# The down weights of the experts issued from ScalarE's queue instead of SyncE's

## What was changed

The two down loads of a pair leave SyncE's program and enter ACT's. For the first pair ACT issues both behind its stores of the normalised rows; for each later pair it issues them when it has seen the down matmuls of the pair before end, ahead of its copy of that pair's results. Gate and up loads stay with SyncE, which no longer waits for `down_done` or, before the first pair, for `ssd_stored`.

```diff
@@ SyncE
             for s in range(RING):
                 sp.wait_ge(S("out_done"), 4 * (s + 1))
                 for q in range(2):
                     load_half(0, s // 2, s % 2, q)
-            load_dn(0, 0)
-            sp.wait_ge(S("ssd_stored"), 16 * 4)
-            load_dn(0, 1)
             for i in range(1, NPAIR):
                 for q in range(2):
                     sp.wait_ge(S("gu_used"), 2 * i - 1 + q)
                     for h in range(2):
                         for w in range(2):
                             load_half(i, h, w, q)
-                sp.wait_ge(S("down_done"), 2 * i)
-                for h in range(2):
-                    load_dn(i, h)
@@ ScalarE
+            def load_dn(i, h):
+                act.dma_start(dn[h], down[2 * i + h]).then_inc(S("dn_landed"), 16)
...
             act.dma_start(h2_dram[0:TP].rearrange("(j p) d -> p j d", p=P), hn[:, 0:2, :]).then_inc(S("h2_stored"), 16)
             act.dma_start(h2_dram[TP:T], hn[0:TS, 2, :]).then_inc(S("h2_stored"), 16)
+            act.wait_ge(S("ssd_stored"), 16 * 4)
+            for h in range(2):
+                load_dn(0, h)
 
             for i in range(NPAIR):
                 act.wait_ge(S("gu_used"), 2 * i + 2)
...
                 s.activation(sg, psum[:, 0, 0:CW], ACT.Silu).then_inc(S("gate_silu"), 1)
                 act.wait_ge(S("down_done"), 2 * i + 2)
+                if i + 1 < NPAIR:
+                    for h in range(2):
+                        load_dn(i + 1, h)
                 if i:
                     act.wait_ge(S("y_stored"), 16 * i)
                 s.activation(ys[:, 1024:2048], psum[:, 3:5, :].rearrange("p b n -> p (b n)"), ACT.Copy)\
```

More of the change, by code:

```diff
@@ L356, in _ @@
             gate, up = (a[f"w_exp_{x}"][0].rearrange("e (p k) n -> e p (k n)", p=P) for x in ("gate", "up"))
-            down = a["w_exp_down"][0].rearrange("e (k p) n -> e p k n", p=P)
             def load_half(i, h, w, q):
@@ L363, in load_half @@
                   .then_inc(S(f"gu_landed{q}"), 16)
-            def load_dn(i, h):
-                sp.dma_start(dn[h], down[2 * i + h]).then_inc(S("dn_landed"), 16)
             for s in range(RING):
@@ L380, in _ @@
                             load_half(i, h, w, q)
-                sp.wait_ge(S("down_done"), 2 * i)
-                for h in range(2):
-                    load_dn(i, h)
+            down = a["w_exp_down"][0].rearrange("e (k p) n -> e p k n", p=P)
             gate, up = (a[f"w_exp_{x}"][0].rearrange("e (k p) n -> e p k n", p=P) for x in ("gate", "up"))
```

## The program it belongs to

```python
def hmoe(h, P, l):
    ...
    comb = jnp.einsum('nk,nke->ne', wts, jax.nn.one_hot(e_idx, N_EXPERTS, dtype=F32)).astype(h.dtype)
    hg = jnp.einsum('nd,edf->nef', xf, P['w_exp_gate'][l])   # w_exp_gate, w_exp_up: 32 x 2048 x 256
    hu = jnp.einsum('nd,edf->nef', xf, P['w_exp_up'][l])
    act = jax.nn.silu(hg) * hu * comb[:, :, None]
    out = jnp.einsum('nef,efd->nd', act, P['w_exp_down'][l]) # w_exp_down: 32 x 256 x 2048
    return out.reshape(bsz, t, d)
```

## Baseline

| | before |
|---|---|
| time, median of 3 runs | 1605.95 us (1604.79 to 1607.29) |
| the profiled execution | 1605.56 us, span 1603.8 us |
| PE busy | 1263.1 us (79%) |
| DVE, ACT, POOL busy | 516.2, 262.2, 269.5 us |
| queue q1 (SyncE's) | 361.38 MB, 62.0% of 16 engines' span |
| queue q10 (ACT's) | 5.95 MB, 1.3% |
| chain that ended last | PE 26%, DMA 23%, of it gate and up weights (slot<-in_w_exp_up) 19% |

### Its profile

One profiled execution on the slowest core, in us unless ns is written; L12 is line 12 of the kernel. 1 busy time (PEld: TensorE's weight loads), 2 busy tenths in 40 slices (PEclk: granted clock), 3 DMA queues, 4 the chain that ended last, 5 costly groups with the idle time before them and its releaser, 6 DMA issues.

```text
span 1603.8 us, 16848 instructions
## 1 busy us (share of the span) xinstructions
PE 1263.1 (79%) x6812; PEld 718.7 (45%) x6812; DVE 516.2 (32%) x1006; ACT 262.2 (16%) x503; POOL 269.5 (17%) x580
## 2 busy tenths in 40 slices
PE   2878998699998999677788975778887787777725
PEld 1535665366565666443455754323332233223213
DVE  0412566362541541813462133111111111111144
ACT  1432111021322321322211032000000000000011
POOL 3070388860000000110002001100010000100010
PEclk9878999799997998787898975899998899989957
DMA  9996455264573473388242331599999999999641
GB/s 309 349 349 204 158 176 170 75 210 153 173 255 113 129 238 118 112 263 265 72 161 73 134 157 66 232 416 421 415 409 403 414 397 398 403 407 409 244 139 67
DMA packets 189504, 387.19 MB, mean 241 GB/s; under 512 B 15436, under 2 KB 153062, under 8 KB 161967
## 3 DMA queue, kind: packets, MB, share of 16 engines
q1 hardware_dynamic: 176176, 361.38, 62.0%
q0 software_dynamic: 6784, 18.76, 3.4%
q10 hardware_dynamic: 6464, 5.95, 1.3%
HBM read 385.97 MB, written 23.15 MB: 255 GB/s over the span
## 4 chain that ended last, share of the span: by engine, by line
PE 26%; DMA 23%; DVE 5%; issue 1%; SPq 1%; ACT 1%; POOL 1%; DVEq 0%; POOLq 0%; ACTq 0%
DMA slot<-in_w_exp_up 19%; PE psum L1310 10%; PE psum L1255 4%; PE psum L1015 4%; PE psum L903 2%; DMA slot<-in_w_out 1%; PE psum L1265 1%; DMA slot<-in_w_ada 1%; SPq L362 1%; DMA mem<-moe_output,idx 1%; PE psum L1334 1%; PE psum L913 1%; DVE xT L2018 1%; PE psum L1178 0%; DVE xT L2054 0%
## 5 line engine op out<-in xcount | busy, mean ns | idle before, releaser
L986 PE MATMUL psum<-hT,slot 128*128 128x320 f32 (+1 forms) x1248 | 356.1, 445 | 7.8 <-ACT hT L660 7.8
L1310 PE MATMUL psum<-slot,mem 128*64 128x512 f32 x1024 | 257.3, 661 | 83.9 <-DMA slot<-in_w_exp_up 83.1
L986 PEld LDWEIGHTS psum<-hT,slot 128*128 128x128 f32 (+1 forms) x1248 | 238.0, 193 | 115.0 <-issue 25.9
L1310 PEld LDWEIGHTS psum<-slot,mem 128*64 128x64 f32 x1024 | 85.0, 152 | 254.8 <-issue 169.2
L913 PE MATMUL psum<-slot,cT 128*2 128x256 f32 x1536 | 109.2, 431 | 44.4 <-DMA slot<-in_w_ada 44.3
L1991 DVE TENSOR_TENSOR sq<-sq,psum 128x256 f32<-128x256 f32 x16 | 6.7, 421 | 379.7 <-ACT sq L858 379.7
L1334 PE MATMUL psum<-mem,sq 128*64 128x512 f32 x512 | 113.4, 595 | 8.3 <-issue 7.1
L554 POOL DMA_INDIRECT moe_output<-mem,idx x16 | 15.9, 996 | 483.1 <-ACT mem L862 459.1
L627 ACT ACTIVATE rows<-psum 2x256 f32<-2x256 f32 x192 | 71.9, 374 | 128.4 <-PE psum L913 92.3
L1015 PE MATMUL psum<-mem,slot 128*128 128x320 f32 x256 | 84.5, 491 | 6.0 <-DMA slot<-in_w_out 5.7
L913 PEld LDWEIGHTS psum<-slot,cT 128*2 128x2 f32 x1536 | 38.3, 91 | 102.9 <-DMA slot<-in_w_ada 46.8
(11 more groups left out here) (409 smaller groups left out, 1285.1 us busy)
## 6 DMA issues: line engine op xcount, KB each, us to landing
slot<-in_w_ada SPq DMA_DIRECT2D x48, 2048.0 KB, 15.2
slot<-in_w_exp_gate SPq DMA_DIRECT2D x64, 1024.0 KB, 13.0
slot<-in_w_exp_up SPq DMA_DIRECT2D x64, 1024.0 KB, 16.3
mem<-in_w_exp_down SPq DMA_DIRECT2D x32, 2048.0 KB, 17.5
slot<-in_w_in SPq DMA_DIRECT2D x19, 2048.0 KB, 9.0
slot<-in_w_out SPq DMA_DIRECT2D x8, 2048.0 KB, 14.3
mem<-in_x_prompt ACTq DMA_DIRECT2D x1, 2048.0 KB, 12.3
moe_input<-mem ACTq DMA_DIRECT2D x1, 2048.0 KB, 7.4
```

The source lines that it names most:

```text
L986: last = mm(psum[0:wd, grp % 2, 0:T], w[:, k, q * P:q * P + wd], hT[:, k, :], start=(k == 0), stop=(k == KD - 1))
L1310: last = mm(psum[rows_, 0, :].rearrange("p (w n) -> p w n", w=2), xe[i % 2][:, k, rows_], gate_up[h][:, :, k, :], start=(k == 0), stop=(k ...
```

## Timing with the edit

The kernel now needs 0.58% more time.

| | before | after |
|---|---|---|
| time, median | 1606.53 us (1604.79 to 1607.29, 5 runs) | 1614.05 us (1612.84 to 1620.76, 5 runs) |
| ratio | | 1.0058, 95% interval 1.0036 to 1.0080 |
| the profiled execution | 1605.56 us, span 1603.8 us | 1620.76 us, span 1618.9 us |
| queue q1 (SyncE's) | 361.38 MB, 62.0% | 294.27 MB, 50.8% |
| queue q10 (ACT's) | 5.95 MB, 1.3% | 73.06 MB, 12.0% |

The kernel is slower by 7.5 us in the medians. A ratio with its interval need not equal the quotient of the two medians, which is 1.0047 here: by the ratio the loss is 0.58%, or 9.3 us.

A forecast was written before the change was run, and what follows sets the result against it. The prediction took the DMA engines, at 403 GB/s, to bound the kernel from 1100 us to the end of the experts. It summed 1605.95 + 5.7 (last pair) + 1 (start) to 1612.6 us, predicted as 1612, range 1603 to 1619.

The forecast's parts named there:

- The middle of the stage is limited by the DMA engines, so the queue that issues a load does not matter there: Middle pairs of the experts: DMA engines are full at 403 GB/s, so the 31.2 us period stays.
- The last pair's second half shares the engines with its down weights and lands 5.7 us later, and the end moves with it: Last pair: on two evenly shared queues the down weights overtake part of the second half, adding 5.7 us at the end.
- the order of landing before for a strict one: Each pair before the change: gate and up land whole ahead of the down weights, which take 10.4 us.
- The second assumption behind the term: Middle pairs: the next down load enters ACT's queue some 11.4 us before the next second half lands.
- At the start the load shares the engines with the first gather, which costs 1 us, at worst 3: Ahead of the experts: the first down load, moved near 986 us, shares engines with the first gather; 1 us, at worst 3.
- The way to a faster kernel: Expert stage: two queues feed the engines better, 410 instead of 403 GB/s, 8 us less, about 1604 us; faster given 0.13.

The follow-up runs named there:

- the last two experiments: Changed kernel with first pair's down loads held behind the first gather: 1611.21 us; kernel before with those loads held until ACT's row stores: 1615.32 us.

## Looking back

### Why the time was forecast well and its parts were not

**The main cause.** The change moved the first pair's down weights, 4.2 MB, from an early time with room (issued at 930.72 us) to right behind ACT's stores of the rows (992.31). There they run beside GpSimd's six small scatters, which write the list of rows for each slot, and beside the read back of that list. The first gather, and with it every expert, waits for this chain. GpSimd's wait for the scatters rose from 1.41 to 6.42 us and its wait for the list from 2.29 to 3.17, and TensorE stood idle for 22.86 us instead of 16.89 ahead of its first expert work. Moving that load alone to ACT's queue, at this late time, made the kernel slower by 0.38% (0.19 to 0.57%): 1615.32 against 1607.64 us. Issuing it about as late from SyncE's queue, beside ACT's stores of the rows and with nothing else changed, made it slower by 0.60% (0.41 to 0.79%): 1615.32 against 1607.98 us. The whole change costs 0.58% (0.36 to 0.80%).

**"The middle of the stage is limited by the DMA engines, so the queue that issues a load does not matter there": nearly right.** With the first pair's load back in its old place and all the others on ACT, the kernel took 1609.88 against 1607.64 us, a ratio of 1.0008 whose interval (0.9992 to 1.0024) holds 1. With the last pair's put back as well it took 1609.6 (ratio 1.0020, 1.0004 to 1.0036), and with the first pair's load on ACT but behind the first gather 1611.21 against 1607.98 (1.0028, 1.0008 to 1.0048). By the medians these are 2.0 to 3.2 us, by the ratios 1.3 to 4.5; the forecast had 0. The traces agree that something is lost: from the first transposes to the end of the last down matmuls the three kernels that load the later pairs' down weights from one queue took 512.8, 513.9 and 514.5 us, and the four that use two queues took 519.5, 518.4, 516.5 and 514.1.

Three things change together in these four kernels. TensorE's waits for gate and up fell from 83.1 to 21.0 us in the kernel after, and about 60 us of waiting for the gathers of the next pair's rows came in their place; such a gather lands in 15.6 to 15.9 us when loads come on two queues and in 11.6 when they come on one. The chain that ended last runs through the down weights for 9 to 14% of the span, where it ran through gate and up for 19%. And TensorE's granted clock, up to the last half, is 0.88 to 0.90 instead of 0.91 to 0.92. Which of them costs the 2 to 3 us was not tried.

The Trainium skill, DMA: Bandwidth & Descriptors, section "Queues, rings and completion order", says that each DMA engine takes turns between the queue rows that have work, a packet at a time. By that rule GpSimd's gathers get a smaller share beside two busy rows than beside one. The gathers' landing times of 11.6 and 15.6 us agree with it in direction.

**"The last pair's second half shares the engines with its down weights and lands 5.7 us later, and the end moves with it": wrong in size, by nearly all of it.** This was the largest term of the sum. With the first pair's load in its old place, putting the last pair's down loads back as well, behind the halves on SyncE's queue, gave 1609.6 us where 1609.88 was measured with them on ACT: 0.3 us, not 5.7, and at most 3.2 between the far ends of their two intervals. The term took the order of landing before for a strict one, in which 10.4 us of down weights still have to come when the last half has landed. The trace shows much less, in windows of 2 us on the kernel before, from the moment that the last half is there (the last two columns are DMA share and GB/s):

```profile
1504.00:1506.00 2.00, 2.00 (x6) 0.77 (x8) 0.00 (x0) 0.00 (x0) 0.00 (x0) 0.50 0.92 389
1506.00:1508.00 2.00, 2.00 (x8) 0.50 (x7) 0.00 (x0) 0.00 (x0) 0.00 (x0) 0.64 0.53 225
1508.00:1510.00 2.00, 2.00 (x12) 0.59 (x10) 0.00 (x0) 0.00 (x0) 0.00 (x0) 1.00 0.38 160
1510.00:1512.00 2.00, 2.00 (x12) 0.70 (x10) 0.00 (x0) 0.00 (x0) 0.00 (x0) 1.00 0.17 70
1512.00:1514.00 2.00, 1.06 (x6) 0.20 (x2) 0.42 (x1) 0.38 (x1) 0.00 (x0) 1.00 0.04 16
```

Twice the sum of the shares is 4.1 us of full engines, not 10.4. On one queue, too, most of the down weights were already in when the half's last part landed. The kernel after has no less left to move when its last half is there, at 1521.21:

```profile
1522.00:1524.00 2.00, 2.00 (x8) 0.62 (x6) 0.00 (x0) 0.00 (x0) 0.00 (x0) 0.56 1.03 426
1524.00:1526.00 2.00, 2.00 (x8) 0.52 (x6) 0.00 (x0) 0.00 (x0) 0.00 (x0) 0.59 0.84 356
1526.00:1528.00 2.00, 2.00 (x12) 0.68 (x10) 0.00 (x0) 0.00 (x0) 0.00 (x0) 1.00 0.43 180
1528.00:1530.00 2.00, 2.00 (x10) 0.43 (x6) 0.00 (x0) 0.00 (x0) 0.00 (x0) 1.00 0.08 33
```

With the 0.8 us up to 1522 that makes about 5.5 us. Of the 10.4 us of down weights, then, some 6.3 us had moved ahead of the last half's landing before and 4.9 after: the half gave up no more to them on two queues than on one. The share falls off over 10 us in the kernel before, so some of the 16 engines end well ahead of others; that the half waited for the slowest of them is our reading, and was not tried. The second assumption behind the term, a fixed lag of 11.4 us from the down load's entry to the half's landing, fell as well (31.2 less 20 is 11.2, a slip that makes 0.1 us). The last down load entered ACT's queue at 1512.46, 8.8 us ahead of the last half. And in the trace of the kernel with the first pair's load on ACT behind the first gather, where the last pair's down loads come from ACT too, the last second half was not waited for at all (both halves run as one block of 13.90 us), and what came last, by 0.81 us, was the down weights.

**"At the start the load shares the engines with the first gather, which costs 1 us, at worst 3": right that the late load delays the first gather's landing, wrong in what it shares with, and too small.** The engines had emptied when the gather ran, and it was not slower: from its issue to TensorE's first transpose it took 4.3 us before (1004.67 to 1008.99) and 4.4 after (1015.12 to 1019.53). What shared was the chain ahead of it, six scatters and a read, which the forecast did not look at. In the trace this cost 6.0 us (23.5 against 17.5 from the rank matmul, the last small matmul of the routing, to the transposes). A mean DMA share of 0.38 in the window from 980 to 1000 us was read as room, while the quiet time behind the stores (a share of 0.01 to 0.03 from 996 to 1002 us) was one in which small transfers were on the critical path.

**The sum.** Forecast: 1 at the start, 0 in the middle, 5.7 at the end, 1612 us. By the runs: 6 at the start, 2 to 3 in the middle, about 0 at the end. The total is nearly the same, and the measured 1614.05 us lies in the range of 1603 to 1619, because the missed start and the end that did not come cancel. That is luck. The way to a faster kernel, a stage at 410 instead of 403 GB/s from two queues, did not occur: up to the landing of the last half the stage moved 407 GB/s before and 400 after, and 400 to 404 in all four kernels with two queues against 407 to 408 in the three with one.

**Left open.** In the profiled execution of the kernel after, 4.6 us of its 15.1 lie ahead of the change, and 2.1 us are won back behind the stage. The cause of neither was tried. In the traces of the five other kernels that were tried, the rank matmul stands at 993.93 to 996.47, so the 991.51 of the kernel before is an early one rather than the 996.07 after a late one. The kernel before ranged from 1596.49 to 1611.6 us over the 17 runs beside the last two experiments, so a few us in a single trace need no cause in the change.

### What to carry to other kernels

Before you move a bulk load, look at which small transfers run in the place that it is moved to, and whether anything waits for them: a low mean DMA share there can mean that a chain of small transfers is the critical path. Give such a load an early place where only compute is waited for, or hold it behind the chain. When the DMA engines are already full, moving a load to another engine's queue gives no bandwidth, and the transfers of a third queue can take longer beside it: the gathers took 15.6 us to land instead of 11.6.

### What was unexpected of the hardware

Scatters that carry only 8 bytes for each row landed in a median of 2.5 us on DMA engines that were idle for most of them, in 6.5 us beside a 4.2 MB load on ACT's queue, and in 8.6 us where that load came on SyncE's queue while ACT's held 2.6 MB of stores. In that last kernel the stores were slowed as well: the larger one, of 2 MB, landed in 15.6 us instead of 7.4.

The issue of the two down loads at the start took ACT 2.74 us behind its stores, against 0.91 us when its queue was empty (issued behind the first gather). It was not on the path here.
